# Ten projection blocks made by token and turned afterwards, in an encoder block on one core

### Which function is being tuned?

```python
def token_mixers(h, ...):
    p = h @ w_in                       # (256, 2048) @ (2048, 11296)
    q_a, k_a, v_a, z_a, a_a, b_a, q_d, k_d, v_d, gate_a, gate_d = jnp.split(p, idx, axis=-1)
    qkv = silu(centred_depthwise_conv(concat([q_a, k_a, v_a]), conv_w))     # 5 taps along the tokens
    ...  # gated delta rule on q_a, k_a, v_a, gated by z_a    -> y_a
    ...  # differential attention on q_d, k_d, v_d           -> y_d
    merged = sigmoid(gate_a) * (y_a @ w_branch_a) + sigmoid(gate_d) * (y_d @ w_branch_d)
    return merged @ w_out
# then x + that, a router, 32 experts (top 2 of one group) and a final RMSNorm
```

### What was edited?

All blocks are made by token. For the ten blocks wanted by channel ScalarE then copies the two banks to SBUF ("raw", in the place where the finished values will stand), TensorE turns the 128x128 tiles back into the same banks after the first pair of chunks of the next block, and the convolution (or the copy of aq, ak) reads the banks from there. The first stage of the delta rule, and its second half, may start one slot later, one rest in the attention's order is a slot shorter, and the last load of the final gain goes to another place.

```diff
--- before.py
+++ after.py
@@ -66,7 +66,7 @@
 MIX_FROM, GDN_AGAIN, ATT_FROM = 3, 10, 16
 CONV = ("q", "k", "v")
 TAPS = 5
-TOKEN_MAJOR = ("z", "av", "ga", "gd")
+TURNED = ("q", "k", "v", "aq", "ak")
 
 
 LEVELS = 6
@@ -80,7 +80,7 @@
 ATT_END = {"norm": (2, 1, 0), "turn": (0, 1, 0)}
 GDN_BATCHES = HEADS // 2
 RESTS = [{"norm": 1, "gram": 1, "out": 2}] * 2 + [{"norm": 1, "out": 2}] * 2
-ATT_RESTS = {"norm": 3, "pv": 1}
+ATT_RESTS = {"norm": 2, "pv": 1}
 
 
 DIAG = 7
@@ -100,6 +100,11 @@
     return sum(kind in CONV for kind, _, _ in BLOCKS[:b + 1])
 
 
+def turned_blocks(b):
+
+    return sum(kind in TURNED for kind, _, _ in BLOCKS[:b + 1])
+
+
 def chunk_of(direction, step):
 
     return divmod(step if direction == 0 else T // CH - 1 - step, 2)
@@ -141,10 +146,12 @@
     for b in range(len(BLOCKS)):
         for s in range(KC // 2):
             order.append(("pair", b, s))
-            if conv:
+            if b and s == 0 and BLOCKS[b - 1][0] in TURNED:
+                order.append(("turned", b - 1, 0))
+            elif conv:
                 order.append(conv.pop(0))
             if gdn and (gdn[0][1] < 2 or b >= GDN_AGAIN):
-                todo = gdn if (b, s) >= (GDN_AGAIN if gdn[0][1] >= 2 else MIX_FROM, TAPS + 1) else None
+                todo = gdn if (b, s) >= (GDN_AGAIN if gdn[0][1] >= 2 else MIX_FROM, TAPS + 2) else None
             else:
                 todo = att if b >= ATT_FROM and not gdn else None
             if rest:
@@ -388,6 +395,13 @@
         aq, ak = at(AQK, HEADS, T), at(AQK + 2048, HEADS, T)
         av = at(AQK + 4096, TT, QK)
 
+        def raw(b):
+
+            kind, _, i = BLOCKS[b]
+            if kind in CONV:
+                return at(QKV + 1024 * CONV.index(kind), TT, NB)
+            return at(AQK + 2048 * (kind == "ak") + 1024 * i, TT, NB)
+
         def gate(br, k):
 
             n = 4 * br + k
@@ -423,7 +437,7 @@
         gu_part = at(LATE + 1024, 512)
         silu_g, hid = at(LATE + 1536, 4, SLOTS), at(LATE + 1536 + 256, 4, SLOTS)
         junk, x_scaled = at(2 * SLOT, 512), at(3 * SLOT, TT, D // 2)
-        g_last = at(SLOT_AT[len(PIECES) % NSLOT], D)
+        g_last = at(EXTRA, D)
         xe = at(XE, KC, 2 * SLOTS)
         rt = at(LATE + 2048, 8, TT, NE)
         logits = take(TT, NG + NE)
@@ -447,6 +461,7 @@
         y_split_h, y_split_l = sem("y_split_h"), sem("y_split_l")
         m_split_h, m_split_l = sem("m_split_h"), sem("m_split_l")
         conv_read = sem("conv_read")
+        raw_copied, raw_turned = sem("raw_copied"), sem("raw_turned")
         block_out = sem("block_out")
         gdn_sem = {e: sem(f"gdn_{e}") for e in ("dve", "act", "pool", "pe")}
         att_sem = {e: sem(f"att_{e}") for e in ("dve", "act", "pool", "pe")}
@@ -607,7 +622,7 @@
             for i in range(NSLOT, len(PIECES)):
                 sp.wait_ge(weights_used, used_by(*PIECES[i - NSLOT]))
                 load_piece(i)
-            sp.wait_ge(weights_used, used_by(*PIECES[len(PIECES) - NSLOT]))
+            sp.wait_ge(weights_used, used_by(*PIECES[len(PIECES) - NSLOT + (SLOT_AT.index(EXTRA) - len(PIECES)) % NSLOT]))
             sp.dma_start(g_last, g_final.partition_broadcast(P)).then_inc(final_in, 16)
             sp.wait_ge(route_dve, ROUTE_FLAG)
             sp_over = sp.value_load(over_i[0:1, 0:1], min_val=0, max_val=1)
@@ -692,15 +707,6 @@
                                   g_log[:, t, (k % 2) * 8:(k % 2) * 8 + 8], start=True, stop=True)
                 last.then_inc(set_pe, 1)
 
-            def by_channel(m, b0, moving, first, final):
-
-                pe.wait_ge(split_l, m + 1)
-                w = w_part[m % STAGES]
-                for j in range(4):
-                    last = thrice(bank(b0 + j // 2)[:, (j % 2) * T:(j % 2 + 1) * T], [p[:, j * P:(j + 1) * P] for p in w],
-                                  moving, first and j % 2 == 0, final)
-                last.then_inc(chunk_used, 1)
-
             def by_token(m, b0, stationary, first, final):
 
                 pe.wait_ge(split_l, m + 1)
@@ -710,7 +716,6 @@
                 last.then_inc(chunk_used, 1)
 
             def pair(b, s):
-                kind = BLOCKS[b][0]
                 b0 = PROJ + 2 * (b % 2)
                 if s == 0 and b >= 2:
 
@@ -725,8 +730,16 @@
                             last = turn_x(t, range(12, KC))
                         last.then_inc(set_pe, 1)
                 for c in (2 * s, 2 * s + 1):
-                    (by_token if kind in TOKEN_MAJOR else by_channel)(
-                        KC * b + c, b0, [h[:, c, :] for h in h_part], c == 0, c == KC - 1)
+                    by_token(KC * b + c, b0, [h[:, c, :] for h in h_part], c == 0, c == KC - 1)
+
+            def turn_raw(b):
+
+                pe.wait_ge(raw_copied, turned_blocks(b))
+                for j in range(4):
+                    for t in range(TT):
+                        o = bank(PROJ + 2 * (b % 2) + j // 2)[:, (j % 2) * T + t * P:(j % 2) * T + t * P + P]
+                        last = turn(o, raw(b)[:, t, j * P:(j + 1) * P], ident)
+                last.then_inc(raw_turned, 1)
 
             DHT = [(d, h, t) for d in range(2) for h in range(2) for t in range(2)]
 
@@ -900,6 +913,8 @@
                         fold_quarters()
                     if (i, s) == (1, KC // 2 - 1):
                         decay_sums()
+                elif what == "turned":
+                    turn_raw(i)
                 elif what == "gdn":
                     gdn_stage(i, s)
                 elif what == "att":
@@ -1213,6 +1228,17 @@
             def flat(ap):
                 return ap.rearrange("p a b c d -> p (a b c d)").rearrange("p (x n) -> p x n", n=512)
 
+            def copy_raw(b):
+                act.wait_ge(chunk_used, KC * (b + 1))
+                if BLOCKS[b][0] in CONV and conv_blocks(b) == 4:
+
+                    act.wait_ge(gdn_sem["pe"], gdn_count.value("pe", (1, "norm"), 1))
+                if BLOCKS[b][0] in CONV and conv_blocks(b) == 6:
+
+                    act.wait_ge(gdn_sem["pe"], gdn_count.value("pe", (1, "first")))
+                    act.wait_ge(gdn_sem["pool"], gdn_count.value("pool", (1, "lt3")))
+                act_(raw(b), banks[:, PROJ + 2 * (b % 2):PROJ + 2 * (b % 2) + 2, :], ACT.Copy).then_inc(raw_copied, 1)
+
             def block_end(b):
                 kind, _, i = BLOCKS[b]
                 src = banks[:, PROJ + 2 * (b % 2):PROJ + 2 * (b % 2) + 2, :]
@@ -1221,7 +1247,10 @@
                     y = {"q": qT, "k": kT, "v": vT}[kind]
                     ins = act_(y, y, ACT.Silu)
                 else:
-                    act.wait_ge(chunk_used, KC * (b + 1))
+                    if kind in TURNED:
+                        act.wait_ge(raw_turned, turned_blocks(b))
+                    else:
+                        act.wait_ge(chunk_used, KC * (b + 1))
                     if kind == "ga" and i == 0:
 
                         act.wait_ge(gdn_sem["pe"], gdn_count.value("pe", (GDN_BATCHES - 1, "norm"), 1))
@@ -1304,10 +1333,14 @@
                     if (i, s) == Y_EARLY:
                         act.wait_ge(chunk_used, M0 - KC // 2)
                         y_high(0)
-                elif what == "conv" and s == TAPS or what == "end" and BLOCKS[i][0] not in CONV and i < len(BLOCKS) - 1:
+                elif what == "end" and BLOCKS[i][0] in TURNED:
+                    copy_raw(i)
+                    if i == 1:
+                        decay_exp()
+                elif what == "conv" and s == TAPS or what == "turned" and BLOCKS[i][0] not in CONV:
                     block_end(i)
-                elif what == "end" and i == 1:
-                    decay_exp()
+                elif what == "end" and i < len(BLOCKS) - 1:
+                    block_end(i)
                 elif what == "gdn":
                     gdn_stage(i, s, min(fed_to + 2, M0 + LEAD))
                 elif what == "att":
@@ -1560,14 +1593,7 @@
                 kind, col, _ = BLOCKS[b]
                 y = {"q": qT, "k": kT, "v": vT}[kind]
                 if k == 0:
-                    dve.wait_ge(chunk_used, KC * (b + 1))
-                    if conv_blocks(b) == 4:
-
-                        dve.wait_ge(gdn_sem["pe"], gdn_count.value("pe", (1, "norm"), 1))
-                    if conv_blocks(b) == 6:
-
-                        dve.wait_ge(gdn_sem["pe"], gdn_count.value("pe", (1, "first")))
-                        dve.wait_ge(gdn_sem["pool"], gdn_count.value("pool", (1, "lt3")))
+                    dve.wait_ge(raw_turned, turned_blocks(b))
                 tap = (2, 0, 1, 3, 4)[k]
                 o = tap - 2
                 lo, hi = max(0, -o), T - max(0, o)
```

### What did one profiled run look like?

The page is one execution under the profiler, slowest core; times in us unless marked ns, Lnnn a source line. Parts: engine busy times, 40 slices in busy tenths (PEclk is TensorE's granted clock), DMA queues, the critical chain, the costliest instruction groups (busy, mean ns, idle before and its releaser), DMA issues.

```text
span 1861.2 us, 28783 instructions
## 1 busy us (share of the span) xinstructions
PE 1792.5 (96%) x12183; PEld 1149.6 (62%) x12183; DVE 894.5 (48%) x1495; ACT 545.2 (29%) x899; POOL 71.2 (4%) x48
## 2 busy tenths in 40 slices
PE   7999999999999999999899999999999999999995
PEld 7989999987777787888644344443444433444342
DVE  6875576755656776675323233332333323323233
ACT  5653444534436675454211000000000000000003
POOL 0002020020200000100000000000000000000001
PEclk9999999999999999999999999999999999999998
DMA  6543333333333448675699999999999999999995
GB/s 242 182 160 126 124 118 125 123 115 134 116 127 123 160 158 296 230 286 190 226 422 421 421 421 421 421 421 421 420 421 421 421 421 421 421 420 422 421 421 243
DMA packets 127997, 539.80 MB, mean 290 GB/s; under 512 B 15601, under 2 KB 15867, under 8 KB 78075
## 3 DMA queue, kind: packets, MB, share of 16 engines
q1 hardware_dynamic: 127595, 537.92, 73.5%
q10 hardware_dynamic: 272, 0.01, 0.0%
HBM read 535.80 MB, written 2.10 MB: 289 GB/s over the span
## 4 chain that ended last, share of the span: by engine, by line
PE 44%; DMA 4%; DVE 2%; issue 0%; ACT 0%; SPq 0%; DVEq 0%; ACTq 0%
PE banks L1032 22%; PE banks L1056 11%; PE banks L1018 6%; DMA arena<-in_w_exp_up_dram 4%; PE banks L1073 4%; DVE arena L1904 1%; PE banks L1041 1%; PE banks L1004 0%; ACT arena L1399 0%; SPq L557 0%; DVE arena L1964 0%; DVEq L301 0%; DVE arena L1795 0%; DVE late L1876 0%; DVE arena L1940 0%
## 5 line engine op out<-in xcount | busy, mean ns | idle before, releaser
L666 PE MATMUL banks<-rounded 128*128 128x256 f32 (+1 forms) x1280 | 444.9, 348 | 6.2 <-DVE rounded L1496 6.2
L667 PE MATMUL banks<-rounded 128*128 128x256 f32 (+1 forms) x1280 | 431.5, 337 | 0.0
L668 PE MATMUL banks<-rounded 128*128 128x256 f32 (+1 forms) x1280 | 431.4, 337 | 0.0
L1496 DVE TENSOR_TENSOR rounded<-arena,rounded 128x512 fp32r<-128x512 f32 x480 | 327.6, 710 | 190.0 <-ACT rounded L1183 187.1
L1183 ACT ACTIVATE rounded<-arena 128x512 fp32r<-128x512 f32 x480 | 292.8, 629 | 357.8 <-PE banks L668 340.1
L1032 PE MATMUL banks<-arena 128*64 128x512 f32 x1392 | 367.3, 597 | 2.9 <-DMA arena<-in_w_exp_up_dram 2.8
L1904 DVE SCALAR_TENSOR_TENSOR arena<-banks,arena 128x512 f32<-128x512 f32 x248 | 186.0, 750 | 220.2 <-PE banks L1073 207.3
L666 PEld LDWEIGHTS banks<-rounded 128*128 128x128 f32 x1280 | 243.4, 190 | 41.5 <-issue 8.7
L668 PEld LDWEIGHTS banks<-rounded 128*128 128x128 f32 x1280 | 243.5, 190 | 26.0
L667 PEld LDWEIGHTS banks<-rounded 128*128 128x128 f32 x1280 | 243.8, 190 | 22.6
L1032 PEld LDWEIGHTS banks<-arena 128*64 128x64 f32 x1392 | 108.6, 137 | 182.9 <-issue 181.3
(11 more groups left out here) (273 smaller groups left out, 1170.3 us busy)
## 6 DMA issues: line engine op xcount, KB each, us to landing
arena<-in_w_exp_down_dram SPq DMA_DIRECT2D x90, 1024.0 KB, 26.4
arena<-in_w_in_dram SPq DMA_DIRECT2D x88, 1024.0 KB, 4.9
arena<-in_w_exp_gate_dram SPq DMA_DIRECT2D x87, 1024.0 KB, 26.0
arena<-in_w_exp_up_dram SPq DMA_DIRECT2D x87, 1024.0 KB, 25.5
upper<-in_w_exp_up_dram SPq DMA_DIRECT2D x41, 1024.0 KB, 25.0
upper<-in_w_exp_gate_dram SPq DMA_DIRECT2D x41, 1024.0 KB, 26.1
upper<-in_w_exp_down_dram SPq DMA_DIRECT2D x38, 1024.0 KB, 25.7
arena<-in_w_out_dram SPq DMA_DIRECT2D x16, 1024.0 KB, 5.4
```

Source lines behind the costliest of these rows:

```text
L666: mm(out, lh, rh, start=first, stop=False, skip_group_check=True)
L667: mm(out, lh, rl, start=False, stop=False, skip_group_check=True)
L668: return mm(out, ll, rh, start=False, stop=final, skip_group_check=True)
L1496: tt_(low, unit(m // 4)[:, m % 4, :], high.bitcast(F32), ALU.subtract).then_inc(split_l, 1)
```

### What were the times without the change?

| what | value |
|---|---|
| time, median of 3 runs | 1861.08 us (1859.51 to 1862.41) |
| time of the profiled execution | 1862.95 us |
| its span | 1861.2 us |
| mean granted TensorE clock | 0.993 |
| TensorE busy | 1792.5 us, 96% of the span |
| VectorE busy | 894.5 us, 48% |
| ScalarE busy | 545.2 us, 29% |
| GpSimd busy | 71.2 us, 4% |

### What did the forecast say?

TensorE was taken to bound the kernel where the change acts: 1861.1 - 12.8 (wider products) + 9.3 (turns) + 1 (delta rule waits) = 1858.6 us, range 1852 to 1867.

### What happened to the run time?

New time over old: 1.0037, so close to no change.

| what | before | after |
|---|---|---|
| time, median | 1861.59 us (12 runs, 1859.34 to 1862.55) | 1868.4 us (12 runs, 1864.39 to 1870.86) |
| ratio after / before | | 1.0037, 95% interval 1.0029 to 1.0045 |
| profiled execution, its span | 1862.95 us, 1861.2 us | 1867.8 us, 1866.0 us |
| TensorE busy | 1792.5 us | 1794.2 us |
| VectorE busy | 894.5 us | 893.2 us |

The change made the kernel slower by 6.8 us. The forecast was 1858.6 us, with a range up to 1867.

The account below looks back on a forecast made before the run.

Parts of the forecast that it names:

- That TensorE bounds the stage, and the price is the distance between starts: Where the change acts: TensorE busy 9 tenths or more, products back to back, cost per chunk set by distance between starts.
- The removed 12.8 us: TensorE products of ten blocks of sixteen chunks: 1.44 us a chunk becomes 1.36, so 12.8 us are removed.
- The turns, 9.3 us: On TensorE's path: eight turns of 128 columns cost 0.93 us a block, 9.3 us for ten blocks.
- Neither the copy nor VectorE's convolution should hold TensorE: At each turned block: ScalarE's copy done 1.7 us after the last product, TensorE having 2.7 us of chunks before turning.
- One microsecond for stages of the mixers: Slots shrink by 0.16 us, so a delta rule stage may be waited for now and then: 1 us allowed.
- The clock was taken as constant: TensorE where the change acts: taken to run at full granted clock, with no term for a fall.
- The forecast's own rival: Turns wait 1.5 us for a late ScalarE copy in each of ten blocks: about 1873 us; slower by over 0.2%: 0.20.

Follow-up runs that it names:

- the late turn and the short taps: Changed kernel with aq and ak turned one slot later and the last two taps of the first block's convolution covering 8 tokens only: 1861.44 us, ratio 1.0001.
- the short taps alone: Changed kernel, turns left in place, with the last two taps of the first block's convolution covering 8 tokens only: 1868.2 us, ratio 1.0040.

### Why was the prediction wrong?

The prediction said 1858.6 us, a small gain: 12.8 us off by wider products, 9.3 us on by turns, 1 us for waits. It came out slower, at 1868.4 us, outside the range of 1852 to 1867, and slower by over 0.2%, to which the prediction gave a chance of 0.20.

**Main cause.** The wider products gave 10.3 us in the changed kernel, and the turns took 8.9 us of it back on TensorE's own path, which the prediction had nearly right. What made the kernel slower is what TensorE then idled for: 3.4 us for two late copies (ScalarE copies each finished block to SBUF before TensorE turns it), 1.1 us for the convolution and 1.3 us more for stages of the mixers, and beside that a halved clock, 1.7 us for each fall. With products by token alone, nothing copied or turned, the kernel took 1851.6 us (9.4 faster). With copies and turns alone, products as before, it took 1874.1 us (13.05 slower). With both, but aq and ak turned one slot later so that TensorE no longer waits for their copies, it took 1864.4 us, 4.0 under the changed kernel (3.5 if each is compared with the kernel before as measured beside it); with the wait for the first block's convolution away as well (part of two taps left out), 1861.4 us, level with before.

**That TensorE bounds the stage, and the price is the distance between starts: right.** The stage from the first product of the projection to the first of the branch projections took 689.3 us before and 696.8 after, and all of these 7.5 us are found in distances between TensorE's starts.

**The removed 12.8 us: mis-sized.** It was computed from distances of 0.12 and 0.227 us; the two rows of 512 columns that it names are 0.22 us apart to two decimals, and 0.227 is the usual distance. Over the whole stage, products that follow each other start 119.8 ns apart on average at 256 columns (1801 of them) and 228.8 ns at 512 (1011), since about a third of the latter start 230 to 240 ns apart. Then a chunk goes from 1.438 to 1.373 us, and 160 chunks save 10.4 us. Measured were 10.3 us in the changed kernel and 10.6 with products by token alone. A small difference of two large terms has to be taken from means over many rows.

The Trainium skill, page "TensorE: Matmul & The Clock Gate", section "Back-to-back issue gap", gives for the isolated gap at full clock the columns divided by 2.4 GHz plus 2.5 ns. An estimate from that page would be 1.310 and 1.295 us a chunk, so 2.4 us saved in all. The trace doesn't agree: 119.8 and 228.8 ns are 13 and 15 ns above the columns divided by 2.4 GHz, and the measurement decides.

**The turns, 9.3 us: right.** 8.9 us in the changed kernel, 9.0 in the kernel with the turns alone.

**"Neither the copy nor VectorE's convolution should hold TensorE": the step that failed.** The prediction had ScalarE's copy done 1.7 us after the block's last product, behind one split only, with 2.7 us of products in front of the turn. In eight of the ten blocks TensorE indeed didn't wait for the copy, though it started 1.0 to 5.3 us after the last product and not always behind one split only. In two, stages of the delta rule stand ahead of the copy in ScalarE's fixed order and made it late. At the end of the first block "ak" they are, behind two splits, 0.64 us idle for TensorE, a squaring and a copy of 1.03 and 0.60 us, 0.77 us idle for VectorE's sums, a table load of 1.28 us and a square root of 0.30 us; the copy started at 363.13 us, 6.5 us after the block's last product, and TensorE idled 2.40 us. At the end of the second block "aq" it was a table load and a square root, and 0.8 us were lost. Between starts the two waits come to 3.4 us. The wait for the convolution is 1.1 us, at the third block: the taps of the first block end one slot later than before, and the two banks are wanted for the third block's products.

The table load is as the Trainium skill, page "ScalarE: Activation LUTs", section "What ACT_TABLE_LOAD costs", states it, about 1283 ns; the trace agrees with 1.28 us. The page adds a drain of about 1380 ns for a switch; the square root starts 1.29 us after the load's start here, so this trace shows none.

**One microsecond for stages of the mixers: right in kind and size.** They were waited for 1.3 us longer, and 1.2 us longer with the products by token alone.

**The clock was taken as constant: missed.** At the end of the 2.40 us wait or right behind it the granted clock fell to 0.53 over 3.6 us (1.2 of 2.4 GHz for nearly all of it), which cost up to 1.7 us, in all three traces that have this wait and the wide products. With the later turn neither wait nor fall was there, in one trace. With narrow products and turns a wait of 2.3 us at the same place had no fall behind it, so that the wait brings the fall is not shown.

**The forecast's own rival** was a late copy in each of the ten blocks, 1.5 us each, 1873 us. It had the mechanism, but it acts in two blocks only.

With the measured terms the sum is 1861.6 - 10.3 + 8.9 + 3.4 + 1.1 + 1.3 + 1.7 = 1867.7 us, against 1868.4 measured. What stays open: the second fall of the clock in the first trace (at 71 us) did not come again, so it moves between executions, and its share in the median isn't known. Whether falls are more frequent in the changed kernel is open too: over 12 of its runs the mean granted clock was 0.9924, and over 21 of the kernel before 0.9925, but on a second chip it was 0.992 over 5 runs against 0.993 over 9, and one fall of 3.4 us to half makes 0.001. That removing the wait for the convolution brought 2.95 us where the turns were late, and 0.6 where they were not, is not explained either; both fit 1.1 us only within the scatter of such runs. From the branch projections to the first product of the experts, where TensorE has the same work in every kernel, the eight traces took 206.7 to 209.9 us, so a difference of one or two microseconds between two executions can't be given to one wait.

### What carries over to other kernels?

A change that trades a few nanoseconds on each of many products for a handful of extra instructions has to be summed from mean distances between starts over hundreds of rows: the usual distance in place of the mean, with rounding, was worth over 2 us here. When a new step depends on an engine that works in fixed order, look at every place where the step is put, not at the typical one: of ten copies, the two that stood behind a table load, one of them also behind waits for other engines, made all of the 3.4 us. Where nothing waits for such a step at once, it can be moved one slot later, which brought 3.5 to 4.0 us here.

### What did the runs show of the hardware that was not expected?

- The fixed part of a product: at full clock, products with 128 stationary columns of this float32 split followed each other at 119.8 ns with 256 moving columns and 228.8 ns with 512, so halving their number saved only about 11 ns for each product left out.
- Turns of float32 tiles of 128x128 on TensorE followed each other at 0.11 us at full clock (eight with the step to the next product took 0.85 us) and at about 0.2 us behind the wait at 364 us in the changed kernel's second trace, where the clock was halved (1.62 us): their pace followed the granted clock like that of products.
- A fall of the granted clock came at the end of, or within 1.2 us behind, a TensorE wait of 2.4 us in three of three executions with wide products, and not behind one of 2.3 us in the one execution with narrow ones. Other falls moved from execution to execution: 71 us in one trace of the changed kernel and not in its second, 725 and 1821 us with the late turn and the short taps, 733 us with the short taps alone, 738 us in the kernel with the turns alone:

```profile
368.00:372.00 4.00, 1.70 (x15) 1.50 (x14) 1.77 (x5) 3.79 (x6) 0.00 (x0) 1.00 0.00 0
738.20:741.80 3.60, 3.60 (x10) 2.78 (x10) 3.60 (x7) 2.40 (x5) 0.00 (x0) 0.53 1.08 415
```

These are windows of that run's trace: the clock is whole just behind its wait, and halved at a place where TensorE was busy all the time.
